# Four gather buffers and a GpSimd loop in groups of four tiles, in a mixture-of-experts trunk

### What does this kernel compute?

```python
def hier_moe(h, wg1, bg1, wg2, bg2, w_gate, w_up, w_down):   # 4 groups x 8 experts
    ...                                                      # top-1 group, top-2 experts in it
    return routed_experts(xf, expert, weight, w_gate, w_up, w_down)

# routed_experts: the rows of each expert are gathered, multiplied and added back
def expert_block(args):
    xe, e = args
    return (jax.nn.silu(xe @ w_gate[e]) * (xe @ w_up[e])) @ w_down[e]
# x = x + hier_moe(rms_norm(x), ...)
```

### Which lines change?

There are four buffers for gathered rows instead of two, at another place in the arena, and `gather_now` has four entries. GpSimd gathers four tiles first, then tiles 4 and 5, and its loop takes four tiles a turn, for the number of tiles rounded up to a multiple of four, with a gather and a scatter for each; the two scatters behind the loop go into it. VectorE waits on four semaphores before it stages a tile in its loop, peels its first turn, and raises `staged` three times more at the end; ScalarE raises `y_kept` three times at the end instead of once. The two memsets stand ahead of the wait for the lists' product instead of behind it.

```diff
@@ -29,7 +29,8 @@
 ROUND = float(3 << 22)
 T = P // 4
 MOST = 126
-NG = MOST + 6
+NG = MOST + 8
+ROW_BUFS = 4
 QW = D // 4
 QF = FF // 4
 LN_EXP = "natural_log_exp_and_others"
@@ -213,9 +214,9 @@
                   view(R1 + 12288 * b + 8192, KF, D)) for b in range(RING)]
         pair_of = [arena[:, R1 + 12288 * b:R1 + 12288 * b + 8192].rearrange("p (m k n) -> p m k n", m=2, k=KD)
                    for b in range(RING)]
-        x_rows = [view(E0 + QW * b, QW) for b in range(2)]
+        x_rows = [view(E0 + 3072 + QW * b, QW) for b in range(ROW_BUFS)]
         y_rows = [view(E0 + 512 + QW * b, QW) for b in range(2)]
-        x_now = view(E0 + 1928, QW)
+        x_now = view(E0 + 1932, QW)
         xT = view(E0 + 1024, 2, P)
         gated = view(E0 + 1280, P)
         hidden = view(E0 + 1408, P)
@@ -229,7 +230,7 @@
         w_router_of = [view(E0 + at, KD, GROUPS + NE) for at in (5408, 2208)]
         b_router_of = [view(E0 + at, GROUPS + NE) for at in (5696, 2496)]
         gather_all = view(E0 + 1664, NG, dt=i32)
-        scatter_all = view(E0 + 1796, NG, dt=i32)
+        scatter_all = view(E0 + 1798, NG, dt=i32)
         hots = view(E0 + 256, 2 * NT, NE)
         hot_pos = view(E0 + 768, 2 * NT, NE)
         at_row = view(E0 + 2560, 2 * NT, T)
@@ -271,7 +272,7 @@
         counts = sb("counts", [P, 4, NE])
         meta = sb("meta", [1, NE, 4], i32)
         total = sb("total", [1, 1], i32)
-        gather_now = [sb(f"gather_now{j}", [P, 1], i32) for j in range(2)]
+        gather_now = [sb(f"gather_now{j}", [P, 1], i32) for j in range(ROW_BUFS)]
         scatter_now = [sb(f"scatter_now{j}", [P, 1], i32) for j in range(2)]
 
         psum = ctx.enter_context(nc.psum_tensor("psum", [P, 8 * BANK], f32))
@@ -333,7 +334,7 @@
                 def s(n):
                     return sem(f"moe{l}_{n}")
                 self.pool_link = s("pool_link")
-                self.rows_in = [s(f"rows_in{b}") for b in range(2)]
+                self.rows_in = [s(f"rows_in{b}") for b in range(ROW_BUFS)]
                 self.scattered = [s(f"scattered{b}") for b in range(2)]
                 self.staged, self.turned, self.xT_kept = s("staged"), s("turned"), s("xT_kept")
                 self.gate_up, self.silu, self.hidden = s("gate_up"), s("silu"), s("hidden")
@@ -1100,7 +1101,8 @@
                     act.wait_ge(m.hid_turned, g + 1)
                     nc.scalar.activation(hiddenT, bank(5)[:, 0:P], ACT.Copy).then_inc(m.hid_kept, 1)
                 keep_y(tiles)
-                nc.scalar.activation(gated[:, 0:1], gated[:, 0:1], ACT.Copy).then_inc(m.y_kept, 1)
+                for j in range(3):
+                    nc.scalar.activation(gated[:, j:j + 1], gated[:, j:j + 1], ACT.Copy).then_inc(m.y_kept, 1)
                 end_phase(act, f"moe{l}")
 
             moe(0)
@@ -1447,6 +1449,10 @@
                 r(nc.vector.tensor_copy(meta[0:1, :, 1], tmpc[0:1]))
                 r(nc.vector.tensor_copy(total[:], upto[0:1, NE - 1:NE]))
 
+                nc.vector.memset(hiddenT, 0.0)
+                dve.wait_ge(stored[1], 16 * PAIRS * once)
+                nc.vector.memset(view(E0 + 3072, ROW_BUFS, QW), 0.0)
+
                 dve.wait_ge(listed, once)
                 found, quarter = bank(2)[:, 0:NG], const[:, C_QUARTER:C_QUARTER + 1]
                 r(nc.vector.tensor_scalar(empty_at, found, 0.0, NO_SLOT, ALU.is_equal, ALU.mult))
@@ -1456,8 +1462,6 @@
                 r(nc.vector.tensor_copy(row_int, row_at))
                 r(nc.vector.tensor_scalar(even_int, row_int, -2, None, ALU.bitwise_and))
                 r(nc.vector.tensor_copy(row_at, even_int))
-                nc.vector.memset(hiddenT, 0.0)
-                nc.vector.memset(view(E0, 4, QW), 0.0)
                 r(nc.vector.tensor_scalar(gather_all, row_at, 2.0, quarter, ALU.mult, ALU.add))
                 nc.vector.sem_inc(lists, 1)
 
@@ -1471,26 +1475,41 @@
                         in1=gain.rearrange("p (q c) -> p c q", c=2).unsqueeze(3).to_broadcast([P, 2, 4, T]),
                         op=ALU.mult).then_inc(m.xT_kept, 1)
 
+                def rows_landed(g):
+
+                    for b in range(ROW_BUFS):
+                        dve.wait_ge(m.rows_in[b], dve.to_reg(((g + (ROW_BUFS - b)) >> 2) * 16))
+
                 def stage_rows(g):
 
                     if isinstance(g, int):
                         dve.wait_ge(m.rows_in[g], 16)
-                        rows = x_rows[g % 2]
+                        rows = x_rows[g]
                     else:
-                        dve.wait_ge(m.rows_in[0], dve.to_reg(((g >> 1) + 1) * 16))
-                        dve.wait_ge(m.rows_in[1], dve.to_reg(((g + 1) >> 1) * 16))
-                        rows = arena[:, ds((g & 1) * QW + E0, QW)]
+                        rows_landed(g)
+                        rows = arena[:, ds((g & (ROW_BUFS - 1)) * QW + (E0 + 3072), QW)]
                     nc.vector.tensor_copy(x_now, rows).then_inc(m.staged, 1)
 
                 stage_rows(0)
                 keep_rows(1)
                 stage_rows(1)
-                with dve.Fori(0, tiles) as g:
+
+                def multiply(g):
                     dve.wait_ge(m.silu, g + 1)
                     nc.vector.tensor_tensor(out=hidden, in0=gated, in1=bank(0)[:, QF:2 * QF], op=ALU.mult
                                             ).then_inc(m.hidden, 1)
                     keep_rows(g + 2)
                     stage_rows(g + 2)
+
+                multiply(0)
+                with dve.Fori(1, tiles) as g:
+                    multiply(g)
+                for j in range(3):
+                    rows_landed(tiles + (j + 2))
+                    nc.vector.memset(view(E0 + j, 1), 0.0).then_inc(m.staged, 1)
+                for b in range(ROW_BUFS):
+                    dve.wait_ge(m.rows_in[b], dve.to_reg((((tiles + 3) >> 2) + (2 if b < 2 else 1)) * 16))
+                nc.vector.memset(view(E0 + 3, 1), 0.0)
 
                 end_phase(dve, f"moe{l}")
 
@@ -1613,24 +1632,21 @@
                         out_offset=bass.IndirectOffsetOnAxis(ap=scatter_now[b][:, 0:1], axis=0), in_=y_rows[b],
                         in_offset=None, bounds_check=last_out_quarter, oob_is_err=False).then_inc(m.scattered[b], 16)
 
-                gather(0, 0, 3)
-                gather(1, 1, 4)
-                for b in range(2):
-                    pool.wait_ge(m.staged, b + 1)
-                    gather(2 + b, b, 5 + b)
+                for g in range(ROW_BUFS):
+                    gather(g, g, 3 + g)
+                for g in range(2):
+                    pool.wait_ge(m.staged, g + 1)
+                    gather(ROW_BUFS + g, g, 7 + g)
                 tiles = pool.value_load(total[0:1, 0:1], min_val=2, max_val=MOST)
-                with pool.Fori(1, (tiles + 1) >> 1) as pair:
-                    for b in range(2):
-                        g = pair * 2 + b
+                fours = pool.to_reg((tiles + 3) >> 2)
+                with pool.Fori(0, fours) as four:
+                    for j in range(4):
+                        g = four * 4 + (j + 2)
                         pool.wait_ge(m.staged, pool.to_reg(g + 1))
-                        gather(g + 2, b, g * 2 + 3)
+                        gather(g + 4, (j + 2) % 4, g * 2 + 5)
                         pool.wait_ge(m.y_kept, pool.to_reg(g + 1))
-                        scatter(g - 2, b, g * 2 + 4)
-                pairs = (tiles + 1) >> 1
-                for b in range(2):
-                    pool.wait_ge(m.scattered[b], pool.to_reg(pairs * 16 + 16))
-                    pool.wait_ge(m.y_kept, pool.to_reg(pairs * 2 + b + 1))
-                    scatter(pairs * 2 + b - 2, b, pairs * 4 + b + 3)
+                        pool.wait_ge(m.scattered[j % 2], pool.to_reg(((g >> 1) + 1) * 16))
+                        scatter(g - 2, j % 2, g * 2 + 6)
                 end_phase(pool, f"moe{l}")
 
             moe(0)
```

### What did one profiled run look like?

One profiled execution on the slowest core, in us unless ns is written; L12 is line 12 of the kernel. 1 busy time (PEld: TensorE's weight loads), 2 busy tenths in 40 slices (PEclk: granted clock), 3 DMA queues, 4 the chain that ended last, 5 costly groups with the idle time before them and its releaser, 6 DMA issues. The chain is left out here.

```text
span 2358.1 us, 53125 instructions
## 1 busy us (share of the span) xinstructions
PE 2077.4 (88%) x21322; PEld 1168.1 (50%) x21323; DVE 709.1 (30%) x1540; ACT 436.3 (19%) x1309; POOL 460.9 (20%) x754
## 2 busy tenths in 40 slices
PE   6999999999978498999899976999939999999982
PEld 2444555555545255555455543444535555555541
DVE  1345555555554411111111115143241111111113
ACT  2223233233332011111111112021001111111110
POOL 1000000000000133443334430000013344434321
PEclk9999999999989699999999997999959999999996
DMA  9656556455402689999999407000075979999995
GB/s 323 229 199 237 210 207 223 178 188 187 164 24 97 245 336 413 417 412 409 397 415 367 182 32 312 0 3 33 30 304 228 396 297 401 419 413 412 409 407 239
DMA packets 153173, 612.87 MB, mean 260 GB/s; under 512 B 20392, under 2 KB 22656, under 8 KB 134672
## 3 DMA queue, kind: packets, MB, share of 16 engines
q1 hardware_dynamic: 129072, 572.18, 61.7%
q0 software_dynamic: 18272, 33.98, 4.0%
q10 hardware_dynamic: 5760, 5.75, 0.7%
HBM read 589.52 MB, written 36.97 MB: 266 GB/s over the span
## 5 line engine op out<-in xcount | busy, mean ns | idle before, releaser
L824 PE MATMUL psum<-arena 128*32 128x256 f32 x11264 | 669.0, 391 | 55.7 <-issue 40.9
L824 PEld LDWEIGHTS psum<-arena 128*32 128x32 f32 x11264 | 374.0, 113 | 299.0 <-issue 110.5
L670 PE MATMUL psum<-arena 128*128 128x512 f32 x1024 | 458.3, 601 | 1.8 <-DVE arena L1173 0.9
L837 PE MATMUL psum<-arena 128*32 128x256 f32 x5696 | 341.0, 379 | 1.2 <-ACT arena L1101 1.2
L1490 DVE TENSOR_TENSOR arena<-arena,psum 128x128 f32<-128x128 f32 x176 | 50.6, 288 | 926.9 <-ACT arena L1098 926.9
L670 PEld LDWEIGHTS psum<-arena 128*128 128x128 f32 x1024 | 193.2, 193 | 224.0 <-issue 223.5
L837 PEld LDWEIGHTS psum<-arena 128*32 128x32 f32 x5696 | 192.9, 110 | 115.5 <-ACT arena L1101 1.6
L1599 POOL DMA_INDIRECT arena<-normed,gather_now x182 | 190.6, 1047 | 146.7 <-POOL gather_now L1595 144.7
L1577 POOL MEMSET scatter_now<- 128x1 int32 x4 | 0.3, 102 | 1091.7 <-DVEq L358 1091.7
L1611 POOL DMA_INDIRECT expert_out<-arena,scatter_now x178 | 182.2, 1023 | 145.4 <-POOL scatter_now L1608 136.2
L595 PE MATMUL psum<-const,arena 128*128 128x128 f32 x664 | 125.9, 302 | 68.0 <-DVE arena L1483 32.6
(11 more groups left out here) (157 smaller groups left out, 1373.9 us busy)
## 6 DMA issues: line engine op xcount, KB each, us to landing
arena<-in_w_gate SPq DMA_DIRECT2D x64, 2048.0 KB, 11.0
arena<-in_w_up SPq DMA_DIRECT2D x64, 2048.0 KB
arena<-in_w_down SPq DMA_DIRECT2D x64, 2048.0 KB, 11.2
arena<-in_w_qkv SPq DMA_DIRECT2D x48, 2048.0 KB, 8.2
arena<-in_w_o SPq DMA_DIRECT2D x14, 2048.0 KB, 8.0
arena<-expert_out SPq DMA_DIRECT2D x16, 1024.0 KB, 10.1
arena<-in_x SPq DMA_DIRECT2D x4, 1024.0 KB, 10.3
normed<-arena ACTq DMA_DIRECT2D x8, 512.0 KB, 7.3
```

The source lines that it names most:

```text
L670: last = nc.tensor.matmul(product_bank(unit), src[:, c, :], w_ring[loaded % RING][:, c, :], start=c == 0, stop=c == KD - 1)
L824: last = nc.tensor.matmul(psum[T * q:T * (q + 1), BANK * GATE_UP:BANK * GATE_UP + 2 * QF], xT[:, k % 2, T * (k // 2):T * (k // 2 + 1)], pa ...
L837: last = nc.tensor.matmul(psum[T * q:T * (q + 1), BANK * DOWN:BANK * DOWN + QW], hiddenT[:, T * c:T * (c + 1)], wslot[b][2][:, c, QW * q:Q ...
```

### How fast was the old version?

| what | value |
|---|---|
| time, median of 3 | 2360.97 us |
| the profiled execution's own time | 2360.04 us |
| its span | 2358.1 us |
| granted TensorE clock, mean | 0.943 of full speed |
| tiles, layer 0 and layer 1 | 91 and 85 |
| gathers / scatters issued by GpSimd | 182 / 178 |
| expert loops | about 816 to 1404 us, and 1757 to 2314 us |

### What did the forecast say?

Weight loads were taken to set the pace through most of both expert layers, with GpSimd's end on both layers' ends. Minus 9, minus 2, minus 2.2, plus 12.5 made minus 1 us: 2360 us, range 2352 to 2367.

### What happened to the run time?

The edit hardly moved the run time (+0.37%).

The changed kernel takes 2368.47 us (median of 20 runs, 2360.47 to 2373.05) against 2359.69 us before (20 runs, 2352.1 to 2364.3). The ratio is 1.0037, with a 95% interval of 1.0026 to 1.0048: 8.8 us slower. The profiled execution took 2367.67 us, its span is 2365.8 us, the mean granted clock 0.943 as before.

What follows compares the result with a forecast made beforehand.

Steps and rivals of the forecast that it cites:

- a change within 0.2%: Whole kernel: time within 0.2% of before, chance 0.60; faster by over 0.2% had 0.22, slower by over 0.2% 0.18.
- 9 us of stalls removed in layer 1: Start of layer 1 and later: four gathers ahead remove nearly all of some 9 us of TensorE stalls and slow products.
- the size of the end, 12.5 us: GpSimd after the last real scatter: one more gather in layer 0 (2.1 us), three gathers and two scatters in layer 1 (10.4).
- GpSimd's end lies on the path of both layers: End of both expert layers: each waits for GpSimd to finish, so added GpSimd work there costs time, 12.5 us in sum.
- The time from the last scatter to the next load: End of layer: the next load is issued 6.4 us after the last scatter, and this stays.
- the 4.7 us read as stalls: Start of layer 1: of TensorE's 16.8 us wait for staged rows, 12.1 is the unavoidable first wait and 4.7 stalls.
- the 1.4 us of issue ahead of a slow product: Layer 1: 1.4 us more of issue stood ahead of a gate/up product of 6.57 us, counted in the 9 us.
- The 2 us of gain that the forecast gave to the gathers in layer 0: Layer 0: about 1 us of stalls removed at its start and perhaps 1 us in its tail.
- The memsets: Path to the first gather: the large memset of 0.91 us and its neighbours leave it, 1.1 us per layer, 2.2 us.
- The added register waits on VectorE: VectorE: four register waits instead of two add about 0.2 us, taken as hidden.
- The way named in the forecast as the strongest to the other side: Layer 1's bandwidth-bound loads absorb the removed stalls, only the longer end remains: 2369 us; slower by over 0.2% had chance 0.18.

### Why was the prediction wrong?

The forecast was 2360 us with a range of 2352 to 2367 us, a change within 0.2% being called the likeliest. The changed kernel took 2368.47 us, 8.8 us more than the kernel before (ratio 1.0037, interval 1.0026 to 1.0048), and 1.5 us above the range. The main cause of the loss is GpSimd's longer end. The barrier at the end of each expert layer waits for GpSimd, and the change, which rounds its loop up to a multiple of four tiles, puts gathers that nobody reads and scatters without a tile behind TensorE's last product. With GpSimd's end put back to what it was and all else of the change kept, the kernel took 2352.47 us, 7.4 us faster than the kernel before (ratio 0.9969, interval 0.9956 to 0.9981). With only the long end added to the kernel before, it took 2373.58 us, 13.7 us slower (1.0062, interval 1.004 to 1.0084).

That this end costs something was forecast. What failed is first the size of the gain set against it, 9 us of stalls removed in layer 1, where the run that has this gain alone measured 3 us, and second the size of the end, 12.5 us, where the two traces show 16.4. The steps, one by one:

- That GpSimd's end lies on the path of both layers was right. From TensorE's last product in a layer to the end of GpSimd's last scatter it took 4.9 us in each layer before the change, and 8.4 and 16.4 us after it.
- The size of that end was forecast as 12.5 us, from what stands behind the last scatter that carries a tile: one more gather in layer 0, three gathers and two scatters more in layer 1. These parts came out as forecast, 2.1 and 10.2 us. But in each layer a gather also stands ahead of that scatter, and the forecast had no term for it. The result to be scattered was ready 0.6 us after the scatter before had ended; GpSimd issued the gather first, and the scatter ended 4.3 us behind TensorE's last product instead of 3.0. So the ends grew by 3.5 and 11.5 us. The time from the last scatter to the next load, taken as fixed, grew by 0.6 and 0.9 us. Together that is 16.4 us by the traces, 4 us above the forecast.
- The stalls of layer 1 were forecast as 9 us of gain, and this is the larger part of the miss. The waits did go: with four buffers TensorE waits for rows only at the first two tiles. But with four buffers, GpSimd's end as before and the memsets where they were, the kernel took 2356.37 us against 2359.38 us: 3 us, with an interval that includes zero (ratio 0.998 to 1.0005). Part of the 9 us was no stall that earlier gathers end. Of the 4.7 us read as stalls, 1.6 us are the wait for the second tile's rows, which is 1.6 us after the change too; and of the 1.4 us of issue ahead of a slow product, 1.3 us are still there. The rest was read from one trace of the kernel before as if every execution had it. The largest piece of it, a gate/up product of 6.57 us instead of 3.66 behind a stall, is missing in the trace of the kernel before with only the long end added, whose loop is the same. From its first weight load to its last product, layer 1 took 587.8 us in the first trace and 579.5 us in the other, as much as with four buffers (577.3 to 579.8 us).
- The forecast took the time that the rows no longer cost as won. Some of it is waited for at the weights instead: between 1860 and 2290 us, TensorE's waits for weights and issue rose from 21.6 to 25.4 us.
- The 2 us of gain that the forecast gave to the gathers in layer 0 were not there: from the end of the first tile to the last product layer 0 took between 571.8 and 573.5 us in every trace, with two buffers and with four.
- The memsets were forecast as 2.2 us of gain and gave about 4: moved early on the kernel before, 2358.23 us against 2362.02 us (ratio 0.9969 to 0.9991); and 3.9 us by the medians between the two kernels with four buffers and GpSimd's end as before. The forecast counted the memsets' own time alone. TensorE waits in that gap. With the memsets alone moved, its idle time ahead of the first turn of layer 0 fell from 7.8 to 6.6 us, and the first product behind it from 6.36 to 5.40 us, while the granted clock of the stretch was 0.61 instead of 0.54 of full speed (in the changed kernel 5.13 us and 0.63). That is closer to the lower level of 1.2 GHz than to 2.4 GHz in all three. The Trainium skill, in "TensorE: Matmul & The Clock Gate", section "What's actually happening", has the array at 1.2 GHz when it comes out of idleness and at 2.4 GHz once it has been busy for a while; the rows agree in kind. In layer 1 only the idle time fell, from 12.1 to 10.7 us.
- The added register waits on VectorE were priced at 0.2 us and taken as hidden, and both hold: VectorE's copy of the gathered rows now starts 0.22 us later behind the instructions ahead of it, and TensorE's period for a tile is 5.8 us before and after.

The sum by the traces: 8.7 us gained, 16.4 us lost. The way named in the forecast as the strongest to the other side, that the removed stalls are absorbed by the weight loads and only the longer end remains, ended at 2369 us, and that it came near the measured time is luck. 2369 us is the time before plus 12.5 us of end, less the 2.2 us of the memsets and the 2 us of layer 0, so it isn't the end alone; the 2 us weren't there, the memsets gave more, and the end cost more. Its mechanism is partly borne out: most of the 9 us didn't show in the times, and TensorE does wait longer for weights. All gains together were 7.4 us of the 13.2 forecast.

### What carries over to other kernels?

Unrolling a loop by more steps than the trip count divides into puts work that nobody needs behind the last real step; where a barrier waits for that engine, each gather and each scatter of such a step costs its full time, here 2.0 us, even if it moves nothing. Put the remainder behind the loop, and leave out what only feeds later iterations. Count from the last instruction of the engine that feeds it, not from the last useful step: work that stands ahead of that step delays it too. Before stalls in one trace are priced, read a second trace of the same loop: here two kernels with the same loop differed by 8 us in the layer.

### What did the runs show of the hardware?

An indirect DMA whose rows are all out of bounds costs GpSimd as much as one that moves a tile. In the end of layer 1, where no gather has a row, it took 1.04 us, and the median over all 192 gathers of the changed kernel is 1.05 us. With the index copy and the hand-over it makes 2.0 us. GpSimd's DMA queue (packets, MB, share of the 16 engines), before and after, shows that the ten gathers and two scatters that the change adds moved no rows, as one tile's rows are 128 KB:

```profile
q0 software_dynamic: 18272, 33.98, 4.0%
```

```profile
q0 software_dynamic: 18848, 33.99, 4.0%
```

They still made 576 packets. The Trainium skill, in "DMA: Bandwidth & Descriptors", section "Latency and other measured facts", puts about 1 us on GpSimd's emission of a DMA, which agrees.

From the end of GpSimd's last scatter to SyncE's first read behind the barrier it takes 6.4 to 8.0 us, in every trace, and the wait in it is put down to GpSimd's queue. It was 7.42 and 6.42 us before the change, and 7.99 and 7.32 us after it. The DMAs issued shortly before make part of the difference: with the long end alone added to the kernel before it was 7.58 and 6.92 us, and with GpSimd's end put back in the changed kernel 7.65 and 6.83 us. Where the rest comes from stays open.
